# Layer 0's expert products on quadrants of TensorE, twelve chunks moved from the plain stream to indexed pairs, four groups' biases preset by ScalarE

## The chip, the cores and the metric

The program runs on the 8 cores of one Trainium2 chip. Four chunks of 64 tokens are computed, each by a pair of cores of which only the even one delivers a result; the odd one runs the same instructions on zeros, and its indexed loads are given indices out of range, so that they fetch nothing. The metric is the time of one execution on the device, in microseconds (us), of the slowest core; in the profile that is core 6. The kernel before took 718.56 us (median of 3 runs, 717.85 to 731.02).

## The reference, cut to what matters

Two layers. Layer 0 mixes tokens with a gated MLP (a projection to 2 x 3072, GELU, a layer norm of one half, a causal 128 x 128 mixing in 8 groups, a product, a projection back), layer 1 with attention in a sliding window. Behind each mixer stands the same retrieval of experts, which moves nearly all the bytes:

```
def peer_ffn(h, w_query, b_query, sub_keys, u_table, v_table):
    ...
    scores = jnp.einsum('thpd,hpnd->thpn', q, sub_keys).astype(jnp.float32)
    top_v, top_i = lax.top_k(scores, PEER_TOPK)
    ...
    expert = (ia * PEER_NKEYS + ib).reshape(T, PEER_HEADS * PEER_TOPK)
    gate = jax.nn.softmax(cand_v, axis=-1).astype(h.dtype).reshape(T, PEER_HEADS * PEER_TOPK)
    ...
        u_sel = jnp.take(u_table, eb, axis=0)
        v_sel = jnp.take(v_table, eb, axis=0)
        act = jax.nn.gelu(jnp.einsum('td,tkd->tk', xb, u_sel), approximate=False) * gb
        return jnp.einsum('tk,tkd->td', act, v_sel)
```

Each token has 8 heads x 16 = 128 experts, and each expert is a row of u and a row of v of 1024 float32 (8 KB in all) in a table of 16384.

## The kernel before, in words

An even core holds 128 tokens in its partitions in layer 0: its own 64 and the 64 before them, which layer 1's window needs. In layer 1 it holds its own 64 twice, with half of the features in each half of the partitions.

**The weights** come as 124 chunks of 128 x 1024 float32 (512 KB) in the order of use: 24 for v, 24 for u, 24 for the projection back, 16 for layer 0's queries, and 36 for layer 1 (attention's query, keys and values, its output, and the queries of the experts). They live in a ring `raw` of RAW = 18 chunks. The first FIRST = 18 chunks are loaded by SyncE's queue from `stream` (L401), one after the other; the others come by twos from `pairs`, by an indirect DMA that GpSimd issues (`pair`, L452 to 464, 1 MB each; on an odd core the index is out of range). A pair waits until its two places in the ring are used up.

**Layer 0's mixer.** For each of the first 72 chunks ScalarE makes a high part (`split_hi`, L523) and VectorE the rest (`split_lo`, L751); TensorE multiplies in three passes (`three`, L1167 to 1170). The v part goes in 6 groups of 4 chunks: three passes for the 128 tokens (`win_products`), then plain float32 products for 64 further tokens (`ext_group`, L1197), each group closed by a matmul that adds its bias (L1175 for the 128 tokens, L1204 for the 64). Group g needs a PSUM bank that `gelu_v` of group g-2 has read. `hT_lo`, one of the operands of the three passes, is made by VectorE (L780) in two halves at the start.

**The experts.** A slot is one expert of each token: GpSimd gathers 128 rows of 8 KB into the ring `uv` of 9 places (L484), VectorE forms the dot product of h and u (L926), ScalarE its GELU (L575), VectorE scales the identity by it and by the gate (`diag`, L947), and TensorE adds diag times v into PSUM. Layer 0 has 128 slots; a product there is two matmuls of 128 x 128 weights by 512 columns, one for each half of the features (L1341), each issued as two instructions, since the type is float32. Layer 1 has 64 slots, with weights of 128 x 64 that write the lower or the upper partitions (L1347). A gather waits until the slot that last used its place is done. The last 3 slots of a layer are gathered in halves, first the three u and then the three v (`gather_halves`, L439 to 450), so that a dot product can start before v has landed. Between the slots of layer 0 TensorE makes the other heads' query products (`QUERY_AT`).

**Between the layers** `add_and_turn` (L792) adds the two halves of PSUM to x, half by half, and turns them; then come attention, layer 1's queries, a top-16 search and the first gather of layer 1.

## Time and profile before

| | |
|---|---|
| time, median of 3 (range) | 718.56 us (717.85 to 731.02) |
| the profiled execution | 717.74 us; span 716.0 us on core 6 |
| spans of the cores that deliver (0, 2, 4, 6) | 712.6, 713.1, 715.0, 716.0 us |
| spans of the others (1, 3, 5, 7) | 661.4, 658.3, 655.4, 655.1 us |
| busy: TensorE, VectorE, GpSimd, ScalarE | 82%, 73%, 43%, 28% of the span |
| bytes moved by DMA | 277.68 MB, 388 GB/s over the span |
| first gather of layer 0, of layer 1 (issued) | 167.82 us, 543.20 us |

In the page, a row of a group gives the busy time of all its instructions and the mean of one, and then the idle time of the engine just before them with what ended most of it. A busy TensorE is not one at its peak, since the ends of its matmuls are modelled. The shares are means over stages that have different limits, so they are read stage by stage.

### The profile page before, as it was taken

The numbers are of one execution on the slowest core, as the hardware profiler recorded it, in microseconds if no ns is written. First come the engines' busy times: TensorE is split into PE (matmuls) and PEld (weight loads), VectorE is DVE, ScalarE is ACT, GpSimd is POOL, SyncE is SP. The second block draws the span as 40 slices with busy tenths as digits, with TensorE's granted clock in tenths as the row PEclk, the third lists the DMA queues.
The fourth block names the chain that finished last, engine by engine and source line by source line (L and its number), as shares of the span: only waits on it lengthen the run. The fifth ranks groups of instructions, "written<-read, shape, count | busy, mean of one in ns | idle before, by whom it ended". The sixth has DMA issues, their size and how long they took to land.

```text
span 716.0 us, 7082 instructions; the slowest of 8 cores (655.1 to 716.0 us)
## 1 busy us (share of the span) xinstructions
PE 586.6 (82%) x2104; PEld 282.6 (39%) x2104; DVE 524.4 (73%) x1233; ACT 200.8 (28%) x437; POOL 304.9 (43%) x259
## 2 busy tenths in 40 slices
PE   7999999994999999687777878878995776666666
PEld 4677777773555544232222222222553231110111
DVE  6575799977968787786969687666236879787564
ACT  4655687643131303020020202001222030202001
POOL 0122443324544455364544535446224456646340
PEclk9999999997999999999999999999998796857665
DMA  8999899988999999999999999999988999999994
GB/s 252 342 359 403 330 358 332 331 303 286 425 421 420 422 422 419 423 421 421 422 421 421 422 420 422 422 419 418 420 341 309 427 418 423 420 421 422 420 421 193
DMA packets 43749, 277.68 MB, mean 388 GB/s; under 512 B 5760, under 2 KB 6272, under 8 KB 12864
## 3 DMA queue, kind: packets, MB, share of 16 engines
q0 software_dynamic: 36224, 257.18, 88.4%
q1 hardware_dynamic: 7488, 20.07, 8.3%
q8 instruction: 16, 0.26, 0.1%
q14 instruction: 21, 0.17, 0.1%
HBM read 276.97 MB, written 0.26 MB: 387 GB/s over the span
## 4 chain that ended last, share of the span: by engine, by line
DMA 33%; PE 30%; DVE 21%; issue 9%; ACT 3%; POOL 2%; SPq 1%; DVEq 0%; POOLq 0%; ACTq 0%
DMA uv<-experts,expert 27%; PE ps L1341 7%; DVE gain L926 6%; PE ps L1197 3%; PE ps L1168 3%; DMA raw<-pairs,pair_row 3%; PE ps L1170 3%; PE ps L1169 3%; PE ps L1232 2%; PE ps L1347 2%; DVE w_lo L751 2%; DMA uv<-experts,expert_uv 2%; DMA raw<-stream 2%; DVE diag L947 2%; PE ps L1279 2%
## 5 line engine op out<-in xcount | busy, mean ns | idle before, releaser
L484 POOL DMA_INDIRECT uv<-experts,expert x186 | 227.3, 1222 | 239.4 <-PE ps L1341 138.3
L1341 PE MATMUL ps<-uv,diag 128*128 128x512 f32 x512 | 247.2, 613 | 57.7 <-DVE diag L947 55.8
L926 DVE CUSTOM_DVE_ANT_0 gain<-uv,h_sb 128x1024 f32<-128x1024 f32 x192 | 234.5, 1221 | 53.6 <-DMA uv<-experts,expert 53.2
L1341 PEld LDWEIGHTS ps<-uv,diag 128*128 128x128 f32 x512 | 90.0, 190 | 197.3 <-DVE diag L947 129.4
L575 ACT ACTIVATE act_v<-dot 128x1 f32<-128x1 f32 x192 | 38.8, 202 | 358.6 <-DVE dot L926 358.4
L1347 PE MATMUL ps<-uv,diag 128*64 128x512 f32 x256 | 98.0, 865 | 50.0 <-DVE diag L947 48.3
L462 POOL DMA_INDIRECT raw<-pairs,pair_row x53 | 63.2, 1193 | 140.1 <-PE ps L1197 55.6
L751 DVE TENSOR_TENSOR w_lo<-raw,w_hi 128x1024 fp32r<-128x1024 f32 x72 | 85.2, 1218 | 27.2 <-ACT w_hi L523 26.5
L523 ACT ACTIVATE w_hi<-raw 128x1024 fp32r<-128x1024 f32 x72 | 75.4, 1059 | 26.7 <-PE ps L1170 19.2
L947 DVE TENSOR_SCALAR diag<-ident,act_v,gate 128x128 f32<-128x128 f32 x128 | 45.0, 351 | 34.0 <-ACT act_v L575 34.0
L1347 PEld LDWEIGHTS ps<-uv,diag 128*64 128x64 f32 x256 | 16.4, 172 | 126.2 <-DVE diag L947 120.5
L1168 PE MATMUL ps<-w_hi,hT_hi 128*128 128x512 f32 x96 | 39.2, 409 | 3.2 <-DVE hT_lo L780 1.8
L1169 PE MATMUL ps<-w_lo,hT_hi 128*128 128x512 f32 x96 | 37.5, 391 | 0.0
L1170 PE MATMUL ps<-w_hi,hT_lo 128*128 128x512 f32 x96 | 37.5, 391 | 0.0
L947 DVE TENSOR_SCALAR diag<-token_sum,act_v,gate 128x64 f32<-128x64 f32 x64 | 20.5, 320 | 16.7 <-ACT act_v L575 16.7
L1232 PE MATMUL ps<-raw,hT 128*128 128x256 f32 x128 | 32.5, 381 | 0.1
L1232 PEld LDWEIGHTS ps<-raw,hT 128*128 128x128 f32 x128 | 23.3, 190 | 10.3 <-issue 7.7
L1168 PEld LDWEIGHTS ps<-w_hi,hT_hi 128*128 128x128 f32 x96 | 18.0, 187 | 12.7 <-DVE w_lo L751 3.8
L1197 PE MATMUL ps<-raw,hT_ext 128*64 128x256 f32 x192 | 22.0, 382 | 0.2 <-DVE hT_ext L989 0.2
L1170 PEld LDWEIGHTS ps<-w_hi,hT_lo 128*128 128x128 f32 x96 | 18.0, 188 | 4.0
L1168 PE MATMUL ps<-w_hi,usT_hi 128*128 128x512 f32 x48 | 19.4, 405 | 0.0
L1169 PEld LDWEIGHTS ps<-w_lo,hT_hi 128*128 128x128 f32 x96 | 18.0, 188 | 3.3
(225 smaller groups left out, 550.5 us busy)
## 6 DMA issues: line engine op xcount, KB each, us to landing
raw<-stream SPq DMA_DIRECT2D x18, 512.0 KB, 15.0
gb<-ln_gb SPq DMA_DIRECT2D x8, 384.0 KB, 7.4
uv<-experts,expert POOLq DMA_INDIRECT x186, 16.4
keys<-keys SPq DMA_DIRECT2D x2, 1024.0 KB, 9.2
raw<-pairs,pair_row POOLq DMA_INDIRECT x53, 9.4
ws_rows<-ws_rows SPq DMA_DIRECT2D x1, 768.0 KB, 24.0
x_sb<-x_win SPq DMA_DIRECT2D x1, 512.0 KB, 4.0
ws<-ws SPq DMA_DIRECT2D x1, 512.0 KB, 14.7
```

What stands on the lines that cost most here:

```text
L462: pool.indirect_dma_start(raw[:, n % RAW:n % RAW + 2, :].rearrange("p a d -> p (a d)"), None, a["pairs"], bass.IndirectOffsetOnAxis(pair_r ...
L484: pool.indirect_dma_start(uv[:, n % UV, :], None, a[f"experts{layer}"], bass.IndirectOffsetOnAxis(expert[:, s:s + 1], 0), bounds_check=EXP ...
L523: nc.scalar.activation(w_hi[:, n % RING, :], raw[:, n % RAW, :], ACT.Copy).then_inc(hi_done, 1)
L751: nc.vector.tensor_tensor(w_lo[:, n % RING, :], raw[:, n % RAW, :], w_hi[:, n % RING, :].bitcast(F32), ALU.subtract).then_inc(lo_done, 1)
L926: nc.vector.tensor_tensor_reduce(gain[:], uv[:, r, 0:D], h[:], 1.0, 0.0, ALU.mult, ALU.add, dot[:, s:s + 1]).then_inc(dot_done, 1)
L947: nc.vector.tensor_scalar(diag[:, (s0 + s) % DIAGS, 0:cols], spread, act_v[:, s:s + 1], gate[:, s:s + 1], ALU.mult, ALU.mult).then_inc(dia ...
L1168: nc.tensor.matmul(to, l_hi, r_hi, start=start, stop=False)
L1169: nc.tensor.matmul(to, l_hi, r_lo, start=False, stop=False)
L1170: return nc.tensor.matmul(to, l_lo, r_hi, start=False, stop=stop)
L1232: mm = nc.tensor.matmul(ps[:, 2 + u % 2, 0:HEAD_COLS], hT[:, c, :], raw[:, n % RAW, i * HEAD_COLS:(i + 1) * HEAD_COLS], start=c == 0, stop ...
L1341: mm = nc.tensor.matmul(ps[:, ACC + half, :], diag[:, at_diag, :], uv[:, r, D + half * HALF:D + (half + 1) * HALF], start=s == 0, stop=last)
L1347: mm = nc.tensor.matmul(ps[j * OWN:(j + 1) * OWN, OWN_ACC, 0:QUARTER], diag[:, at_diag, 0:OWN], uv[:, r, D + j * QUARTER:D + (j + 1) * QUA ...
```

## The change

- **FIRST = 6.** Chunks 6 to 17 are no longer loaded by SyncE's queue but by GpSimd's pairs 0 to 5. Since an odd core fetches nothing there, these places of the ring are zeroed first: chunks 6 to 8 by VectorE, as its first instruction, 9 to 11 and 12 to 17 by GpSimd. Pairs 0 to 2 are issued behind the first clearing, pairs 3 to 5 behind the second. The table of their indices (`pair_at`) is now the second load in SyncE's queue, and VectorE converts it before anything else of its work. `hT_lo` moves from VectorE to GpSimd, between the two triples of pairs. One further pair (chunks 88 and 89, the first of layer 1) is issued ahead of layer 0's gathers.
- **PRESET = 2.** For v's groups 2 to 5 ScalarE writes the bias into the PSUM bank (three instructions, `preset_v`) from rows that SyncE's queue loads broadcast (4 x 256 KB), and the matmuls accumulate on it; the two kinds of bias matmuls of these groups go. SyncE loads the layer norm's gains only after the last preset.
- **Layer 0's experts on quadrants.** A product becomes four matmuls with weights of 64 x 64: tokens b (lower or upper 64 partitions) by half of the features. The first half is written to the token's own partitions, the second to the other 64. For that x's second half is put into PSUM exchanged, once, by two matmuls with the identity, and is copied back exchanged by VectorE at the end of the layer. `diag` has 64 columns instead of 128.
- **Last halves.** The order u0 u1 u2 v0 v1 v2 becomes u0 u1 v0 u2 v1 v2.
- **Small ones.** In layer 1's slots 56 to 60 TensorE makes a matmul that nothing reads (WARM_END), two in slot 60. ScalarE loads the table for Exp after `own_query_out(0)` instead of before it.

```
-FIRST = RAW
+FIRST = 6
+
+ZERO_DVE = (6, 9)
+ZERO_POOL = ((9, 12), (12, 18))
...
+WARM_END = 8
...
+PRESET = 2
...
             sp.dma_start(x[:], a["x_win"]).then_inc(x_in[0], DONE)
+            sp.dma_start(pair_at[:], a["pair_at"]).then_inc(pair_at_in, DONE)
...
+            for g in range(PRESET, V_GROUPS):
+                sp.dma_start(bias_bc[:, g - PRESET, :], a["bias_rows"][ROW_V + g].partition_broadcast(P)).then_inc(
+                    bias_bc_in, DONE)
             sp.wait_ge(hi_done, LOADS_AFTER)
...
+            clear(*ZERO_POOL[0])
             pool.wait_ge(pair_row_done, 1)
-            for k in range(PAIRS_EARLY):
+            pool.wait_ge(pool_cleared, 1)
+            early = (ZERO_POOL[0][1] - FIRST) // 2
+            for k in range(early):
                 pair(k)
+            evict_hT_lo(0)
+            evict_hT_lo(1)
+            clear(*ZERO_POOL[1])
+            pool.wait_ge(pool_cleared, 2)
+            for k in range(early, PAIRS_EARLY):
+                pair(k)
+
+            pair(PAIRS_EARLY)
...
+            def preset_v(g):
+
+                bank = 4 + 2 * (g % 2)
+                act.wait_ge(v_gelu, 2 * (g - 1))
+                nc.scalar.activation(ps[:, bank, :], bias_bc[:, g - PRESET, :], ACT.Copy)
+                for j in range(2):
+                    rows = slice(j * EXT, (j + 1) * EXT)
+                    ins = nc.scalar.activation(ps[rows, bank + 1, 0:V_PIECE],
+                                               bias_bc[rows, g - PRESET, j * V_PIECE:(j + 1) * V_PIECE], ACT.Copy)
+                ins.then_inc(bias_set, 1)
...
+                    if k == N_MIX1 and half == 1:
+                        for b in range(COPIES):
+                            ins = nc.vector.tensor_copy(x[tokens(b), cut], ps[tokens(1 - b), ACC + half, :])
+                        ins.then_inc(x_added, 1)
...
+            seq.add(nc.vector.memset(raw[:, ZERO_DVE[0]:ZERO_DVE[1], :], 0.0))
+            seq.wait()
+            dve.wait_ge(pair_at_in, DONE)
+            nc.vector.tensor_copy(pair_row[:], pair_at[:]).then_inc(pair_row_done, 1)
...
+                        if s == 0:
+                            for b in range(COPIES):
+                                nc.tensor.matmul(ps[tokens(b), ACC + 1, :], ident[:, tokens(1 - b)], x[:, half_cut(1)],
+                                                 start=True, stop=False, skip_group_check=True)
                         for half in range(HALVES):
-                            mm = nc.tensor.matmul(ps[:, ACC + half, :], diag[:, at_diag, :],
-                                                  uv[:, r, D + half * HALF:D + (half + 1) * HALF], start=s == 0, stop=last)
+                            for b in range(COPIES):
+                                mm = nc.tensor.matmul(ps[tokens(b ^ half), ACC + half, :], diag[tokens(b), at_diag, 0:OWN],
+                                                      uv[tokens(b), r, D + half * HALF:D + (half + 1) * HALF],
+                                                      start=s == 0 and half == 0, stop=last, skip_group_check=True)
...
+                    elif SLOTS[1] - WARM_END <= s < SLOTS[1] - SPLIT:
+                        keep_busy(1 + (s == SLOTS[1] - SPLIT - 1))
...
-                if g >= 2:
-
-                    pe.wait_ge(v_gelu, 2 * (g - 1))
+                if g >= PRESET:
+
+                    pe.wait_ge(bias_set, g - PRESET + 1)
...
-                add_bias(ps[:, bank, :], ROW_V + g)
+                if g < PRESET:
+                    add_bias(ps[:, bank, :], ROW_V + g, stop=False)
```

How the instructions move, at three places. First GpSimd from its own first work on, before (the names in brackets are the semaphores that a row waits for; `x11` is a count of equal rows):

```order
L488 MEMSET eps 128x1
L490 MEMSET tail 128x512
L462 DMA raw<-pairs,pair_row 128x2048 [waits pe_done,pair_row_done]
L462 DMA raw<-pairs,pair_row 128x2048 [waits pe_done] x11
L462 DMA raw<-pairs,pair_row 128x2048 [waits lo_done] x23
L484 DMA uv<-experts,expert 128x2048 [waits first_done] x2
```

and with the change:

```order
L510 MEMSET eps 128x1
L512 MEMSET tail 128x512
L515 MEMSET raw 128x3072
L484 DMA raw<-pairs,pair_row 128x2048 [waits pool_cleared,pair_row_done]
L484 DMA raw<-pairs,pair_row 128x2048 x2
L520 ISA
L520 TENSOR_TENSOR hT_lo<-xT,hT_hi 128x512 [waits hT_hi_done] x2
L515 MEMSET raw 128x6144
L484 DMA raw<-pairs,pair_row 128x2048 [waits pool_cleared]
L484 DMA raw<-pairs,pair_row 128x2048 x2
L484 DMA raw<-pairs,pair_row 128x2048 [waits pe_done] x12
L484 DMA raw<-pairs,pair_row 128x2048 [waits lo_done] x24
```

Six pairs that wait for no product of TensorE stand ahead of all others, three of them ahead of `hT_lo`; the pairs that wait for `lo_done` are one more. Second, ScalarE around the first two groups of v, before:

```order
L523 ACTIVATE w_hi<-raw 128x1024
L612 ACTIVATE v_win<-ps 128x2x256
L614 ACTIVATE v_ext<-ps 128x256
L523 ACTIVATE w_hi<-raw 128x1024 x4
L612 ACTIVATE v_win<-ps 128x2x256
L614 ACTIVATE v_ext<-ps 128x256
```

and with the change:

```order
L565 ACTIVATE w_hi<-raw 128x1024
L654 ACTIVATE v_win<-ps 128x2x256
L656 ACTIVATE v_ext<-ps 128x256
L663 ACTIVATE ps<-bias_bc 128x512
L666 ACTIVATE ps<-bias_bc 64x256 x2
L565 ACTIVATE w_hi<-raw 128x1024 x4
```

Three writes of the bias stand behind the GELU of the group that last used the bank, ahead of the next four chunks' high parts. Third, TensorE in the first slots of layer 0, before:

```order
L1259 MATMUL ps<-keys,qT 128x128 x2
L1341 MATMUL ps<-uv,diag 128x512 x4
L1232 MATMUL ps<-raw,hT 128x256 x2
L1341 MATMUL ps<-uv,diag 128x512 x2
L1232 MATMUL ps<-raw,hT 128x256 x2
```

and with the change:

```order
L1407 MATMUL ps<-x_sb,ident 64x512 x2
L1411 MATMUL ps<-uv,diag 64x512 x8
L1297 MATMUL ps<-raw,hT 128x256 x2
L1411 MATMUL ps<-uv,diag 64x512 x4
L1297 MATMUL ps<-raw,hT 128x256 x2
```

Where a slot had two products of 128 tokens it has four of 64, and ahead of the first slot stand the two that put x's second half into PSUM.

## Rows read from the trace of the kernel before

**Rows 1.** Busy time by stage, core 6: length, five engines, granted clock, DMA share, GB/s.

```profile
0.00:25.00 25.00, 19.83 (x71) 11.75 (x71) 15.64 (x23) 14.05 (x19) 0.80 (x7) 1.00 0.89 278
25.00:75.00 50.00, 49.68 (x325) 34.82 (x324) 32.85 (x47) 26.45 (x32) 12.35 (x11) 1.00 0.95 352
100.00:150.00 50.00, 48.73 (x216) 35.78 (x215) 46.81 (x58) 33.56 (x38) 17.57 (x14) 1.00 0.96 345
195.00:245.00 50.00, 50.00 (x174) 30.17 (x173) 37.61 (x98) 14.38 (x44) 22.50 (x20) 1.00 1.01 421
245.00:475.00 230.00, 184.62 (x407) 69.04 (x405) 177.11 (x453) 35.09 (x119) 111.55 (x93) 1.00 1.01 421
520.00:555.00 35.00, 26.35 (x192) 15.80 (x192) 16.76 (x67) 9.80 (x21) 11.80 (x13) 0.88 0.84 323
640.00:690.00 50.00, 33.92 (x82) 5.21 (x80) 34.78 (x79) 6.83 (x24) 24.02 (x22) 0.67 1.01 422
```

**Rows 2.** Timeline of the start: start us, duration us, engine, line; in brackets the idle before.

```profile
0.81 0.53 POOL L490 MEMSET tail<- 128x512 f32 x1
7.07 12.05 SPq L401 DMA_DIRECT2D raw<-stream  x14
...
19.66 1.06 ACT L523 ACTIVATE w_hi<-raw 128x1024 fp32r<-128x1024 f32 x1 [0.79 <-DMA raw<-stream]
...
27.33 3.67 PE L1197 MATMUL ps<-raw,hT_ext 128*64 128x256 f32 x32 [0.23 <-DVE hT_ext L989]
30.29 1.13 POOL L462 DMA_INDIRECT raw<-pairs,pair_row  x1 [28.94 <-PE ps L1197]
```

**Rows 3.** A DMA issue of core 6: count, KB each, median us from issue to landing.

```profile
ws_rows<-ws_rows SPq DMA_DIRECT2D x1, 768.0 KB, 24.0
```

**Rows 4.** The same issue on core 7, whose pairs fetch nothing.

```profile
ws_rows<-ws_rows SPq DMA_DIRECT2D x1, 768.0 KB, 7.1
```

**Rows 5.** Timeline of the v stage: bias matmuls, their neighbours, and ScalarE's GELU.

```profile
30.83 0.60 PE L1204 MATMUL ps<-bias_rows,ident 128*64 128x256 f32 x4
31.26 3.62 PE L1197 MATMUL ps<-raw,hT_ext 128*64 128x256 f32 x32
31.48 0.60 ACT L612 ACTIVATE v_win<-ps 128x512 f32<-128x512 f32 x1 [5.02 <-PE ps L1204]
31.97 0.38 ACT L614 ACTIVATE v_ext<-ps 128x256 f32<-128x256 f32 x1
...
40.59 0.39 PE L1170 MATMUL ps<-w_hi,hT_lo 128*128 128x512 f32 x1
40.82 0.40 PE L1175 MATMUL ps<-bias_hl,own_sum_r 128*128 128x512 f32 x1
41.15 3.67 PE L1197 MATMUL ps<-raw,hT_ext 128*64 128x256 f32 x32
```

**Rows 6.** Timeline: matmuls on whole, half-wide and half-high arrays.

```profile
99.14 1.45 PE L1448 MATMUL ps<-v_win,ws 128*128 128x384 f32 x4
100.53 0.92 PE L1453 MATMUL ps<-v_ext,ws_ext 64*128 64x384 f32 x4
...
482.82 1.98 PE L1341 MATMUL ps<-uv,diag 128*128 128x512 f32 x4 [0.50 <-DVE diag L947]
...
688.03 1.08 PE L1347 MATMUL ps<-uv,diag 128*64 128x512 f32 x4 [0.94 <-DVE diag L947]
```

**Rows 7.** Timeline: the end of layer 0, attention's start, layer 1's queries, the end.

```profile
493.54 5.42 PE L1341 MATMUL ps<-uv,diag 128*128 128x512 f32 x12 [1.25 <-DMA uv<-experts,expert_uv]
...
510.95 1.99 PE L1557 MATMUL ps<-raw,hT 128*128 128x256 f32 x8 [0.49 <-DMA raw<-pairs,pair_row]
...
536.68 1.08 PE L1279 MATMUL ps<-raw,hT 128*64 128x256 f32 x8
537.07 1.28 ACT L707 ACT_TABLE_LOAD   x1
...
706.18 4.89 PE L1347 MATMUL ps<-uv,diag 128*64 128x512 f32 x12 [1.27 <-DMA uv<-experts,expert_uv]
```

More of the change, by code:

```diff
@@ L302, in build, with tokens @@
         SUMS = 3
+        def tokens(b):
+            return slice(b * OWN, (b + 1) * OWN)
         def half_cut(half):
@@ L441, in gather_halves, with v_half @@
                 slots = range(SLOTS[layer] - SPLIT, SLOTS[layer])
+                def v_half(i):
+                    n = SLOT0[layer] + slots[i]
+                    pool.indirect_dma_start(uv[:, n % UV, D:2 * D], None, rows, bass.IndirectOffsetOnAxis(
+                        expert_uv[:, i, 1:2], 0), bounds_check=2 * EXPERTS - 1, oob_is_err=False).then_inc(uv_in[n % UV], DONE)
                 for i, s in enumerate(slots):
@@ L498, in _ @@
             gather_halves(0)
-            for k in range(PAIRS_EARLY, PAIRS_IN):
+            for k in range(PAIRS_EARLY + 1, PAIRS_IN):
                 pair(k)
@@ L1087, in _ @@
                 unit_part(0, 0, part)
+            dve.wait_ge(token_sum_in, DONE)
             experts(0)
@@ L1373, in experts @@
                                 own_score(u)
-            def keep_busy(times):
-                for _ in range(times):
-                    nc.tensor.matmul(ps[:, 6, 0:QUARTER], ones[:].broadcast_to([P, P]), ones[:].broadcast_to([P, QUARTER]),
-                                     start=True, stop=True, skip_group_check=True)
             pe.wait_ge(consts_set, 2)
@@ L1491, in _ @@
             for half in range(HALVES):
-                add_bias(ps[:, ACC + half, :], ROW_OUT + half, start=True)
+                add_bias(ps[:, ACC + half, :], ROW_OUT + half, start=True, stop=False)
             for i in range(SG_GROUPS):
```

68 lines of the change are left out of this document (40 added, 28 removed).

## The prediction, on record before the changed kernel ran

> **What bounds the kernel now.** The spans of all cores come first: the four that deliver take 712.6 to 716.0 us, the others about 655 to 661, so only what an even core does counts; an odd one matters as far as it takes bandwidth. The second view is the busy time by stage [rows 1]. From 195 to 475 us, layer 0's experts, DMA is busy all the time at 421 GB/s, whether TensorE is full (50.00 of 50 us from 195 to 245) or not (184.62 of 230 after it). Layer 1's experts look the same, 422 GB/s from 640 to 690. So a slot costs its bytes: 128 rows of 8 KB are 1.05 MB, and 1.05 / 0.421 is 2.49 us. There only bytes count. Time can be won or lost in three places: ahead of layer 0's first gather, where TensorE is full (49.68 of 50 us from 25 to 75, 48.73 from 100 to 150) and DMA is below its rate (278 to 352 GB/s); between the layers, 323 GB/s from 520 to 555; and behind the last landing. Third comes the timeline of the start [rows 2]: ScalarE splits chunk 5 at 19.66 us, released by the chunk's landing, and the last group of products that waited so begins at 27.33; from then on TensorE is full.
>
> The sum is made against the profiled execution, 717.74 us (span 716.0 and 1.74 around it), 0.8 below the median of 718.56.
>
> **1. The start: chunks 4 and 5 against the pairs, +7.0 us.** Before, SyncE's queue has DMA to itself: its first 18 chunks come in the order of use, the last 14 issued from 7.07 on, and GpSimd's first pair is issued at 30.29 [rows 2]. Now GpSimd has pairs 0 to 2 (chunks 6 to 11, 3.15 MB) ready early. Its clearing of 3072 columns is six times the 512 of `tail` at 0.53, 3.2 us, and ends near 4.6; the indices are the queue's second load. I put the three issues between 5 and 9 us, the time at which chunks 2 to 5 are only being issued. What do two queues do to each other? The same load of SyncE's queue takes 24.0 us from issue to landing beside GpSimd's pairs [rows 3], and 7.1 us on the odd core, whose pairs bring nothing [rows 4]. So a pair in flight is not served behind the older loads; it takes a large share from them. Chunks 6 to 11, wanted later, come in the place of 4 and 5, wanted first, and TensorE takes chunks in order. If the three pairs are served wholly ahead of chunk 5, it is late by 3.15 / 0.421 = 7.5 us; if pairs 3 to 5 are ahead of it too, by 15.0. If the pairs got only what SyncE's queue leaves, it is not late. There is a gain to set against it: the odd core reads 6 chunks instead of 18, and the rate of the first 25 us, 278, could rise toward the 421 that one reader gets; the 3.7 MB from x's landing to chunk 5 would take 8.8 instead of 13.3 us, up to 4.5 us won. The ends are -4 and +15. I take 7.5, the three early pairs and no more, because GpSimd does `hT_lo` and clears 6144 columns (6.4 us) before it issues the next three, and 0.5 back because chunks 6 and 7 lie ready when 5 comes: +7.0. All of it passes on, since TensorE is full from there to the gathers [rows 1]. VectorE's own clearing and GpSimd's `hT_lo` lie in the time before chunk 2 and cost nothing beside it; if chunks came in time, they would cost some 0.5 us. The ISA row ahead of `hT_lo` has no counterpart in the trace: between 0 and some us, under the same cover.
>
> **2. Presets, -2.7 us.** The matmul of L1175 takes 0.23 (40.59 to 40.82), that of L1204 0.43 (30.83 to 31.26) [rows 5]; four groups lose both, 4 x 0.66. ScalarE gains three writes a group, at L612's and L614's price 0.60 + 2 x 0.38 = 1.4 us, beside a group of products for the 64 tokens of 3.6 us; ScalarE is busy for 26.45 of 50 us there [rows 1]. If the broadcast rows land late, TensorE waits in group 2: they stand behind chunk 5 in the queue, 1 MB, and would have to land more than 10 us after it.
>
> **3. Quadrants in the stage, 0.** TensorE's slot takes 1.98 us [rows 6] and the bytes 2.49. With four matmuls side by side a slot should take 1.08, as L1347's two side by side do. Nothing waits for that while DMA is full; the two matmuls that put x into PSUM, and the shorter `diag`, lie under the same cover. The ends are 0 and the second rival.
>
> **4. End of layer 0, -1.9 us.** The last three v halves land 1.25 us apart (0.52 MB each); TensorE takes 5.42 us for them from 493.54, to 498.96 [rows 7]. With 1.08 a slot it ends 1.08 behind the last landing, 493.54 + 2.5 + 1.08 = 497.1. The new order brings v0 forward and u2 back by 1.25 us, behind dot products that are queued anyway: 0. The exchanged copies by VectorE stand where it waits for the turned half: 0.
>
> **5. The pair moved ahead of the gathers, -0.9.** Its 2.49 us of bytes go where DMA is below its rate. What it gives back is what TensorE waited for later pairs: 0.49 at 510.95 [rows 7] and about as much before it. Between nothing and 2.49.
>
> **6. Table load, -0.6.** It occupied ScalarE from 537.07 to 538.35, while the first query's last products end at 537.76 [rows 7].
>
> **7. The end, -1.3.** Twelve matmul records from 706.18 take 4.89 us [rows 7] at half the clock. With WARM_END they should take 1.08 behind the last landing: 706.18 + 2.5 + 1.08 = 709.8 instead of 711.07.
>
> **8. The clock, +1.5.** In layer 1, with L1347, the granted clock is 0.67 of 2.4 GHz from 640 to 690, in layer 0 with L1341 it is 1.00 [rows 1]. TensorE will do in layer 0 what it does in layer 1 now, so layer 0 will end at a mixture of 1.2 and 2.4 GHz, and the work between the layers starts in it. Ends 0 (full clock) and 3; I take the middle: one slot's 0.90 (1.98 less 1.08) and as much of attention's first products.
>
> **Sum:** 7.0 - 2.7 - 1.9 - 0.9 - 0.6 - 1.3 + 1.5 = +1.1, so 718.8; I say 719. With step 1 between 4 and 15 this case runs from 715 to 728.
>
> **Rival A: the pairs do no harm at the start.** SyncE's early loads hold their place, or pairs 0 to 2 come later than I think, and the odd core's bandwidth is a gain. For it: the pairs are behind two clearings and a load of indices; against it [rows 3, 4]. Step 1 is then -1 instead of +7.0: 711, between 705 and 714.
>
> **Rival B: the quadrants are not side by side, and TensorE becomes the bound of layer 0.** A float32 product of 512 columns costs 0.90 us (the two that 1.98 has and 1.08 has not [rows 6]). Overlap is shown for two products that write different partitions of one bank (L1347), and for two that read different partitions and write different banks (L1453: 0.92 against L1448's 1.45). No row has two with different rows of the array into one bank, and a slot begins with just that pair. If only the two that differ in bank can go together, a slot is three steps, 2.70 us, above the 2.49 from which it decides: 128 x 0.21 = 27 us, 746 in all. If none overlap, 3.60: 142 us more, 861. The Trainium skill has a rule for it: the page TensorEngine Tiling (Array Packing), Restrictions and Gotchas, says that different row tiles cannot use the same PSUM bank at the same time. By that rule it is the 746; no run here shows it yet. Against it stands that the two products write different partitions of that bank, as L1347's do.
>
> **Chances.** The forecast 0.52, rival A 0.34, rival B 0.09, something else 0.05. The range of 706 to 730 leaves out rival B, a little of A's lower end and the rest: about 2 in 10. A difference from before counts beyond 2%, 14.4 us, that is below 704.2 or above 732.9. Faster 0.06 (A's end and the unknown), the same 0.84, slower 0.10 (B, and step 1 beyond its end).
>
> **What would show it.** Step 1: the wait of ScalarE's w_hi for `raw<-stream` at chunks 4 and 5, and L1197's successor beginning near 34 instead of 27.3; rival A has it at 27 or below. Step 2: no wait of TensorE for ScalarE in groups 2 to 5, and 9.2 us a group instead of 9.9 (31.26 to 41.15 [rows 5]). Step 3: 421 GB/s from 200 to 480 and eight records in about 1.1 us at full clock; B shows more than 2.5 us a slot and GB/s below 400. Step 4: x's first half added within 1.5 us of the last landing. Step 8: the granted clock in layer 0. The forecast is wrong if the first products for the 64 tokens begin before 30 us.

## The result: 12 us slower, and the profile after

The changed kernel takes 730.73 us (median of 4 runs, 726.08 to 733.98), the kernel before 719.17 beside it: 1.0162 times as long [1.009 to 1.0234]. Measured again (a1 below) it gave 728.12 and 1.0123 [1.0051 to 1.0195]. The forecast, 719 and no change, was too low by 12 us. The profiled execution is the fastest of the four: 726.08 us, span 724.3 on core 4, against 717.74.

The windows of core 4 come first, in the columns of [rows 1]:

```profile
0.00:25.00 25.00, 16.48 (x38) 8.99 (x38) 12.39 (x16) 8.18 (x12) 17.94 (x17) 0.93 0.87 267
25.00:75.00 50.00, 46.40 (x250) 33.06 (x252) 28.46 (x43) 30.73 (x43) 10.55 (x9) 0.86 0.79 296
195.00:245.00 50.00, 41.84 (x260) 18.19 (x253) 42.67 (x117) 11.28 (x38) 26.32 (x21) 1.00 1.01 422
245.00:475.00 230.00, 156.76 (x790) 33.12 (x789) 174.42 (x455) 39.04 (x126) 108.56 (x91) 0.72 1.01 421
520.00:555.00 35.00, 32.33 (x230) 21.42 (x230) 14.36 (x58) 10.95 (x31) 7.24 (x9) 1.00 0.88 350
640.00:690.00 50.00, 35.10 (x80) 5.11 (x76) 37.29 (x96) 6.93 (x24) 22.89 (x19) 0.61 1.01 421
```

Layer 0's experts run at the DMA rate they had before, 421 GB/s, with TensorE far from full (156.76 of 230 us, 184.62 before). What is new is the start: TensorE has 16.48 busy us of the first 25, where it had 19.83, and 46.40 of the next 50, where it was full. The timeline of the start, core 4 (answering [rows 2]):

```profile
6.89 1.14 POOL L484 DMA_INDIRECT raw<-pairs,pair_row  x1 [2.95 <-DVE pair_row L1008]
...
11.95 1.78 POOL L520 TENSOR_TENSOR hT_lo<-xT,hT_hi 128x512 fp32r<-128x512 f32 x1 [1.34 <-ACT hT_hi L581]
...
17.75 1.06 ACT L565 ACTIVATE w_hi<-raw 128x1024 fp32r<-128x1024 f32 x1 [3.89 <-DMA raw<-stream]
21.91 1.02 POOL L484 DMA_INDIRECT raw<-pairs,pair_row  x1 [0.79 <-POOL raw L515]
23.23 1.06 ACT L565 ACTIVATE w_hi<-raw 128x1024 fp32r<-128x1024 f32 x1 [3.81 <-DMA raw<-stream]
24.53 1.87 POOL L484 DMA_INDIRECT raw<-pairs,pair_row  x1 [0.30 <-issue]
29.16 1.06 ACT L565 ACTIVATE w_hi<-raw 128x1024 fp32r<-128x1024 f32 x1 [2.27 <-DMA raw<-stream]
32.94 2.95 ACT L565 ACTIVATE w_hi<-raw 128x1024 fp32r<-128x1024 f32 x3 [2.72 <-DMA raw<-stream]
42.43 3.67 PE L1261 MATMUL ps<-raw,hT_ext 128*64 128x256 f32 x32
```

The four rows of `w_hi` that wait for `raw<-stream` are chunks 2 to 5. Chunk 5 is split at 32.94 instead of 19.66, and the first products for the 64 tokens begin at 42.43 instead of 27.33. Pairs 0 to 2 are issued from 6.89, pairs 3 to 5 from 21.91 to 24.53, both triples ahead of chunks they should have followed.

With the waits came a lower clock. On core 4 TensorE stood for 2 to 3 us ahead of each of chunks 2, 3 and 4, and then (windows of core 4; the granted clock is the third number from the end):

```profile
30.00:35.00 5.00, 2.93 (x6) 1.82 (x6) 2.20 (x2) 2.28 (x4) 0.00 (x0) 0.50 1.02 417
35.00:40.00 5.00, 4.70 (x11) 3.77 (x12) 4.96 (x13) 3.43 (x4) 0.00 (x0) 0.50 0.43 167
```

0.50 is 1.2 GHz, where the kernel before has 1.00 (2.4 GHz) on all four cores from 15 to 45 us. From chunk 5's split to the first products for the 64 tokens it takes 9.49 us here, 7.37 to 8.44 before, and 6.91 on cores 2 and 6 of the changed kernel, whose clock is back at 0.98 and 1.00 from 35 to 40 us.

The DMA queues in two stretches of core 4 (packets, MB, share; q0 is GpSimd's, q1 SyncE's), 12 to 24 us and 24 to 36:

```profile
q0 software_dynamic: 387, 2.91, 70.0%
q1 hardware_dynamic: 427, 0.97, 30.5%
```

```profile
q0 software_dynamic: 461, 3.33, 66.5%
q1 hardware_dynamic: 667, 1.65, 34.9%
```

In the first stretch, with both queues full, they moved nearly the same number of packets, but GpSimd's carry three times the bytes. That is how the pairs overtook the chunks. (In the second GpSimd's queue is empty for a part.) The end of layer 0 and of the kernel, core 4 (answering [rows 7]):

```profile
503.33 3.05 PE L1411 MATMUL ps<-uv,diag 64*64 64x512 f32 x16 [0.55 <-DVE diag L1003]
507.84 1.09 PE L1411 MATMUL ps<-uv,diag 64*64 64x512 f32 x8 [1.47 <-DMA uv<-experts,expert_uv]
509.12 1.09 PE L1411 MATMUL ps<-uv,diag 64*64 64x512 f32 x8 [0.19 <-DMA uv<-experts,expert_uv]
510.24 0.69 DVE L856 TENSOR_TENSOR x_sb<-x_sb,ps 128x512 f32<-128x512 f32 x1 [1.79 <-PE ps L1411]
...
718.32 1.08 PE L1418 MATMUL ps<-uv,diag 128*64 128x512 f32 x4 [0.17 <-DMA uv<-experts,expert_uv]
721.88 0.35 SPq L450 DMA_DIRECT2D y<-h_sb  x1
```

Eight records take 1.09 us, and x's first half is added 1.12 us behind the last landing.

Line numbers differ from kernel to kernel. The table cuts the execution at five instructions of each delivering core's timeline: the first products for the 64 tokens (A), layer 0's first gather (B), x's first half added (C), layer 1's first gather (D), and the store of y (E). Means of four cores in us; for A the range too.

| kernel | median | A | A to B | B to C | C to D | D to E |
|---|---|---|---|---|---|---|
| before | 718.6 | 27.1 (26.0-27.8) | 140.5 | 330.3 | 44.2 | 169.5 |
| changed | 730.7 | 40.1 (38.0-42.4) | 138.2 | 329.4 | 42.3 | 169.5 |
| e1 18 chunks in SyncE's queue | 717.7 | 28.0 (27.6-28.4) | 144.3 | 329.7 | 42.6 | 168.9 |
| e2 pairs held for chunk 4 | 723.4 | 36.0 (35.3-36.7) | 138.2 | 329.3 | 42.3 | 169.0 |
| e3 before + the start | 730.5 | 37.7 (35.9-38.9) | 140.6 | 330.4 | 44.2 | 170.3 |
| e4 before + quadrants | 719.3 | 27.2 (26.4-27.9) | 140.5 | 330.8 | 44.0 | 170.4 |
| e5 rows of 8 KB | 729.6 | 39.3 (37.9-41.5) | 138.1 | 329.6 | 42.9 | 171.1 |
| e6 FIRST = 8, held | 715.6 | 29.4 (28.2-30.4) | 139.2 | 329.4 | 42.6 | 169.3 |
| e7 the same, VectorE's work back | 716.8 | 28.0 (27.1-28.9) | 140.8 | 329.4 | 42.6 | 171.6 |
| e8 e1 without presets | 715.8 | 27.6 (27.1-27.8) | 140.5 | 329.7 | 42.6 | 169.0 |
| e9 small loads first | 723.9 | 34.8 (34.2-35.3) | 138.2 | 330.2 | 42.6 | 170.9 |
| e10 FIRST = 10, held | 714.8 | 27.3 (26.5-27.8) | 138.3 | 330.7 | 43.3 | 169.4 |
| e11 FIRST = 12, held | 717.4 | 27.0 (26.7-27.2) | 140.8 | 329.9 | 42.6 | 169.1 |
| e12 e8, old order, no pair ahead | 720.5 | 27.2 (27.0-27.6) | 140.5 | 330.6 | 43.6 | 169.2 |

From before to changed: +13.0, -2.3, -0.9, -1.9, 0; the store of y is 7.8 us later in the mean of the cores, and the profiled execution 8.3.

### The profile page after: what moved, and what is told of

It reads as the page before. It is cut to its first block, busy times and chain, and to the rows that moved or that the text cites. A ratio compares the mean times of both kernels' runs of the same rounds, so it can differ in the third digit from the quotient of the medians.

```text
span 724.3 us, 8123 instructions; the slowest of 8 cores (643.3 to 724.3 us)
## 1 busy us (share of the span) xinstructions
PE 549.7 (76%) x2612; PEld 228.5 (32%) x2612; DVE 524.9 (72%) x1233; ACT 206.1 (28%) x449; POOL 321.9 (44%) x269
## 4 chain that ended last, share of the span: by engine, by line
DMA 37%; PE 27%; DVE 21%; issue 9%; POOL 2%; ACT 2%; SPq 1%; POOLq 0%; DVEq 0%; ACTq 0%
DMA uv<-experts,expert 30%; DVE gain L982 6%; DMA uv<-experts,expert_uv 4%; PE ps L1411 4%; DMA raw<-stream 3%; PE ps L1225 3%; PE ps L1261 3%; PE ps L1226 3%; PE ps L1227 3%; DVE w_lo L808 3%; PE ps L1418 2%; DVE diag L1003 2%; PE ps L1297 2%; PE ps L1344 2%; POOL uv L506 1%
## 5 line engine op out<-in xcount | busy, mean ns | idle before, releaser
L1411 PE MATMUL ps<-uv,diag 64*64 64x512 f32 x1024 | 191.9, 833 | 91.8 <-DVE diag L1003 89.7
L617 ACT ACTIVATE act_v<-dot 128x1 f32<-128x1 f32 x192 | 38.9, 203 | 381.7 <-DVE dot L982 381.5
L484 POOL DMA_INDIRECT raw<-pairs,pair_row x59 | 69.8, 1183 | 132.5 <-DVE w_lo L808 48.6
L1418 PE MATMUL ps<-uv,diag 128*64 128x512 f32 x256 | 92.8, 819 | 47.3 <-DVE diag L1003 46.1
L1411 PEld LDWEIGHTS ps<-uv,diag 64*64 64x64 f32 x1024 | 32.7, 165 | 235.0 <-DVE diag L1003 224.2
L1003 DVE TENSOR_SCALAR diag<-token_sum,act_v,gate 128x64 f32<-128x64 f32 x192 | 60.7, 316 | 42.3 <-ACT act_v L617 42.3
L1225 PE MATMUL ps<-w_hi,hT_hi 128*128 128x512 f32 x96 | 41.5, 432 | 9.2 <-DVE w_lo L808 9.2
L1226 PE MATMUL ps<-w_lo,hT_hi 128*128 128x512 f32 x96 | 39.5, 411 | 0.0
L1227 PE MATMUL ps<-w_hi,hT_lo 128*128 128x512 f32 x96 | 39.4, 410 | 0.0
L1297 PE MATMUL ps<-raw,hT 128*128 128x256 f32 x128 | 35.4, 404 | 0.1
L1225 PE MATMUL ps<-w_hi,usT_hi 128*128 128x512 f32 x48 | 19.4, 405 | 0.0
L1227 PE MATMUL ps<-w_hi,usT_lo 128*128 128x512 f32 x48 | 18.8, 391 | 0.0
```

The lines of the kernel that those rows point to most:

```text
L484: pool.indirect_dma_start(raw[:, n % RAW:n % RAW + 2, :].rearrange("p a d -> p (a d)"), None, a["pairs"], bass.IndirectOffsetOnAxis(pair_r ...
L1003: nc.vector.tensor_scalar(diag[:, (s0 + s) % DIAGS, 0:OWN], spread, act_v[:, s:s + 1], gate[:, s:s + 1], ALU.mult, ALU.mult).then_inc(diag ...
L1225: nc.tensor.matmul(to, l_hi, r_hi, start=start, stop=False, skip_group_check=True)
L1226: nc.tensor.matmul(to, l_hi, r_lo, start=False, stop=False, skip_group_check=True)
L1227: return nc.tensor.matmul(to, l_lo, r_hi, start=False, stop=stop, skip_group_check=True)
L1297: mm = nc.tensor.matmul(ps[:, 2 + u % 2, 0:HEAD_COLS], hT[:, c, :], raw[:, n % RAW, i * HEAD_COLS:(i + 1) * HEAD_COLS], start=c == 0, stop ...
```

## The experiments

Two theories stood first. **S**: the pairs take the bandwidth that the early chunks need; all else is a small gain. **H**: GpSimd itself is what is late at the start.

**e1, 18 chunks in SyncE's queue again.**

```
-FIRST = 6
+FIRST = RAW
+BIAS_AT = 9
...
-            seq.add(nc.vector.memset(raw[:, ZERO_DVE[0]:ZERO_DVE[1], :], 0.0))
...
-            clear(*ZERO_POOL[0])
...
-            clear(*ZERO_POOL[1])
...
+                if n == BIAS_AT:
+                    for g in range(PRESET, V_GROUPS):
```

> The changed kernel with the first 18 chunks in SyncE's queue again, no clearing of the ring and no early pairs; GpSimd keeps hT_lo, the broadcast bias rows stand behind chunk 9, all else is as changed. Theory S (the pairs take the bandwidth that chunks 2 to 5 need, and nothing else of the change costs time): the first products for the 64 tokens, which begin at 38.0 to 42.4 us on the four cores of the changed kernel and at 26.0 to 27.8 before, begin at 26 to 28.5, and the time is 718.6 less the 5.2 us that the changed kernel is shorter from there to the end (679.4 against 684.6, mean of four cores): 713, between 711 and 716. Rival H (GpSimd is what is late: hT_lo takes 1.9 us a half there against 0.68 on VectorE): the first products begin at 35 or later and the time is above 722.

717.68 us, ratio 0.9993 [0.996 to 1.0026]. The first products came at 27.6 to 28.4, as S said: with hT_lo still on GpSimd, H falls. But the time was outside S's range: A to B took 144.3 us instead of 138.2. What TensorE waited for on core 2 from 28 to 174 us (in all, times, longest), and ScalarE from 28 to 75:

```profile
PE ps L1218 <- DVE w_lo L803: 7.0, 5, 3.2
```

```profile
ACT w_hi L560 <- DMA raw<-stream: 13.8, 6, 4.3
```

The delay had moved: chunks 12 to 17, now with 1 MB of bias rows ahead of them, were still under way when GpSimd's ordinary pairs began.

**e2, the pairs held until chunk 4 has landed.**

```
             clear(*ZERO_POOL[0])
-            pool.wait_ge(pair_row_done, 1)
...
-                pair(k)
             evict_hT_lo(0)
             evict_hT_lo(1)
             clear(*ZERO_POOL[1])
+            pool.wait_ge(pair_row_done, 1)
             pool.wait_ge(pool_cleared, 2)
+            pool.wait_ge(raw_in[4], DONE)
+            for k in range(PAIRS_EARLY):
+                pair(k)
```

> The changed kernel, in which GpSimd does its two clearings and hT_lo first and then waits for the landing of chunk 4 before it issues the first of the six pairs; FIRST stays 6. Theory S: only the order of the bytes was wrong. Chunks 2 to 5 have the bandwidth to themselves and land as before or sooner, the first products for the 64 tokens begin at 25 to 29 us, and the time is 710 to 716. Rival H, or any cost of the six chunks coming from GpSimd's queue as such (odd cores, clearings, issue): they begin at 33 or later, and the time is above 720. If chunks 6 and 7 are the next to be late, there is an idle time of TensorE between 22 and 30 us of the size by which it misses 25 to 29.

723.44 us, 1.0055 [1.002 to 1.009]; first products at 35.3 to 36.7. ScalarE and GpSimd on core 4:

```profile
21.05 1.06 ACT L562 ACTIVATE w_hi<-raw 128x1024 fp32r<-128x1024 f32 x1 [0.84 <-DMA raw<-stream]
21.70 2.12 POOL L484 DMA_INDIRECT raw<-pairs,pair_row  x1 [0.99 <-POOL raw L515]
...
28.32 2.01 ACT L562 ACTIVATE w_hi<-raw 128x1024 fp32r<-128x1024 f32 x2 [6.21 <-DMA raw<-pairs,pair_row]
```

Chunk 5 is in time (21.05), and yet S's numbers are missed; both fall where the rival had them. What is late is chunk 6, the last case in the expectation: its pair was issued at 21.70, behind the second clearing, and ScalarE waited 6.21 us for it. TensorE stood still for 2.7 us until it came. That is less than the 6.5 by which the first products miss S's 29 on this core; the granted clock around its waits is 0.66 as well (20 to 25 and 30 to 35 us), and the rest is not taken apart. So the order of the bytes is one part, and with FIRST = 6 and the pairs held, chunks 6 and 7 are on a path of 6.6 us from issue to use.

**e3, the kernel before with the start alone** (FIRST, clearings, table first, hT_lo on GpSimd; six pairs early), with the lines of the change:

```
-FIRST = RAW
+FIRST = 6
...
+            clear(*ZERO_POOL[0])
             pool.wait_ge(pair_row_done, 1)
+            pool.wait_ge(pool_cleared, 1)
...
+            evict_hT_lo(0)
+            evict_hT_lo(1)
```

> The kernel before with the start of the change alone: FIRST = 6, the clearings, the table of indices loaded and converted first, hT_lo on GpSimd, three early pairs and then three more. Theory S: the first products for the 64 tokens begin 11 to 15 us later than before, at 37 to 43, and the time is 718.6 plus as much: 729 to 735. Rival H and any theory in which another part of the change is what costs time: below 722.

730.49 us, 1.0144 [1.0082 to 1.0206], first products at 35.9 to 38.9, partly ahead of S's 37 to 43. In its time the start alone costs what the whole change costs. It is 10.6 us late here and 13.0 in the whole change, which also loads the broadcast bias rows; whether they are the 2.4 us between, no run shows.

**e4, the kernel before with the quadrants alone**, with the lines of the change:

```
-                cols, spread = ((P, ident[:]), (OWN, token_sum[:, 0:OWN]))[layer]
+                spread = token_sum[:, 0:OWN]
...
+                                mm = nc.tensor.matmul(ps[tokens(b ^ half), ACC + half, :], diag[tokens(b), at_diag, 0:OWN],
```

> The kernel before with the quadrants alone: four matmuls a slot in layer 0, x's second half exchanged, diag with 64 columns. Theory S: from the first gather to x's first half added it takes 329.5 us as in the changed kernel or up to 0.7 more, since the order of the last halves is the old one (330.4 before); the granted clock falls to 0.7 from 245 to 475 us; the time is between 716 and 719. Rival K (the lower clock costs what the shorter slot gives back, and more between the layers): 719 to 723. The second rival of the prediction (quadrants not side by side) would have 746.

719.3 us, 0.9998 [0.9973 to 1.0024]; the granted clock from 245 to 475 us is 0.67 on core 2, DMA 421 GB/s. Neither S's 0.9 nor K's cost is there: B to C 330.8, C to D 44.0, both as before within the scatter of the cores. Why the 0.9 is missing, step 4 below shows.

**e5 and e9, what the shares go by.** Theory **R**: the two queues take turns packet by packet. Against it, **T**: GpSimd's queue comes first, or the shares go by bytes. e5 gives SyncE's chunks 2 to 5 rows of 8 KB:

```
+                elif n % 2 == 0:
+                    sp.dma_start(raw[:, n:n + 2, :], a["stream"][n // 2]).then_inc(raw_in[n], DONE)
```

> The changed kernel, in which SyncE's queue loads chunks 2 and 3 as one transfer whose rows are 8 KB, and chunks 4 and 5 as another (their layout in DRAM is that of the pairs); the pairs stay early. Theory R (the two queues are served packet by packet in turn, so a queue's share goes with the size of its packets): beside the pairs' 8 KB, SyncE's chunks now have half of the rate instead of a third, both queues' packet counts stay equal, chunk 5 lands at 25 to 28 us instead of 31 to 33, the first products for the 64 tokens begin at 33 to 37 us instead of 38 to 42, and the time is 4 to 6 us below that of the changed kernel: 722 to 728. Rival T (the early pairs have what they need whatever the other queue's packets are, because GpSimd's queue comes first or because the shares go by bytes): no change, 38 to 42 us and 728 to 733.

729.58 us, 1.0134 [1.0089 to 1.0179], first products at 37.9 to 41.5: T's numbers, not R's. The queues on core 4 from 12 to 24 us:

```profile
q0 software_dynamic: 393, 2.94, 67.4%
q1 hardware_dynamic: 401, 1.18, 30.3%
```

The counts are equal, as R has it, but SyncE's packets are still 2.9 KB in the mean (1.18 MB / 401): between the chunks stand three loads with rows of 2 KB and 512 B, and each of those small packets waits for a turn as well. So e9 moves these three, and no byte of a chunk:

```
+            sp.dma_start(x_ext[:], a["x_ext"]).then_inc(x_in[1], DONE)
+            sp.dma_start(bias_rows[:], a["bias_rows"]).then_inc(bias_rows_in, DONE)
+            sp.dma_start(token_sum[:], a["token_sum"]).then_inc(token_sum_in, DONE)
             for n in range(FIRST):
```

> The changed kernel with three loads of SyncE's queue moved: the 64 tokens (256 KB, 128 rows of 2 KB), bias_rows (the same) and token_sum (64 KB, rows of 512 B) now stand ahead of chunk 0, where before the first two chunks, and the first four, stood ahead of them. Theory R (the queues take turns by packets): beside the pairs these 384 small packets cost SyncE's queue as many turns as three chunks of 128 packets do, though they are 0.58 MB and three chunks 1.57. Ahead of the pairs they cost 2 us and no turns, so chunk 5 lands 4 to 10 us sooner, at 22 to 28 us, the first products for the 64 tokens begin at 30 to 36 us, and the time is 720 to 727. Rival T2 (the shares go by bytes): SyncE's queue brings the same bytes up to chunk 5, which lands when it did, at 31 to 33, first products at 38 to 42, time 728 to 733.

723.86 us, 1.0065 [1.0042 to 1.0088], first products at 34.2 to 35.3. Core 4, the queues from 12 to 24 us and ScalarE's chunk 5 (with 6 and 7):

```profile
q0 software_dynamic: 371, 2.78, 63.7%
q1 hardware_dynamic: 374, 1.36, 33.5%
```

```profile
28.25 2.97 ACT L563 ACTIVATE w_hi<-raw 128x1024 fp32r<-128x1024 f32 x3 [0.51 <-DMA raw<-stream]
```

Chunk 5, with the same bytes ahead of it, is split at 27.6 us in the mean of the cores, against 32.0 in the changed kernel, and the counts are 371 and 374. T falls in both its forms: the counts are equal, and the same bytes came sooner. The shares go by packets. The Trainium skill says so (DMA: Bandwidth & Descriptors, Queues, rings and completion order): a DMA engine goes round the queues that have work, a packet at a time. The trace agrees, with these counts; how many rows one turn takes, they don't show.

**e6 and e7, FIRST = 8, pairs held until the bias rows have landed.** e7 also gives VectorE hT_lo back, clears all places by GpSimd and converts the table late.

```
-FIRST = 6
+FIRST = 8
...
+            pool.wait_ge(bias_bc_in, (V_GROUPS - PRESET) * DONE)
             for k in range(PAIRS_EARLY):
```

> The changed kernel with FIRST = 8, so that SyncE's queue brings both groups that the first products for the 64 tokens wait for, and with GpSimd waiting for the broadcast bias rows, which stand last in SyncE's queue, before it issues the five pairs 8 to 17. Theory S: nothing then stands in the way of chunks 0 to 7, the first products for the 64 tokens begin at 26.5 to 29 us, the way from there to the first gather stays at 138.2 us, since the bias rows land at some 26 us and the first pair at some 32, before group 2 needs either; the time is 713 (710 to 717). Rival U (what is won at the start is lost behind it, as with 18 chunks in SyncE's queue, because TensorE then waits for chunks 8 to 17): first products as early, but 142 us or more from there to the first gather, and 717 or more.

> The same as the kernel with FIRST = 8, with hT_lo on VectorE again, no clearing on VectorE (GpSimd clears places 8 to 17), and the table of indices loaded behind chunk 3 and converted late, as before the change. Theory S: chunk 0 is split 0.5 to 0.9 us sooner, as before the change (8.66 to 8.98 us against 9.41 to 10.29), and as much of it as is not waiting for chunks 4 to 7 passes on: the time is between equal and 1 us below the kernel with FIRST = 8. If hT_lo on GpSimd is a cost of its own, it is 2 us or more below.

715.56 us, 0.9982 [0.996 to 1.0003], and 716.81, 0.998 [0.9963 to 0.9997]. e6 is in S's range for the time; its first products come up to 1.4 us later than hoped, and A to B is 1.0 us longer. e7 missed S: its median is 1.25 above e6's, not below, though the ratios are the same. Its first products come 1.4 us sooner than e6's, but A to B is 1.6 longer, so its first gather comes no sooner (168.8 us against 168.6). In both chunk 8, the first behind the wait for the bias rows, is split at the same time (33.2 us in the mean of e6's cores, 33.8 of e7's).

**e8, e1 without presets** (all biases by matmuls, no broadcast rows).

```
-PRESET = 2
+PRESET = 6
...
-                        preset_v(i // PER_GROUP + 1)
...
-                    pe.wait_ge(bias_set, g - PRESET + 1)
+                    pe.wait_ge(v_gelu, 2 * (g - 1))
```

> The kernel with 18 chunks in SyncE's queue, and without the presets: all six groups have their bias by matmuls as before the change, and the 1 MB of broadcast bias rows is not loaded; quadrants, order of the last halves and the small parts are as changed. Theory V (in the kernel with 18 chunks it was these bytes that put chunks 11 to 16 behind GpSimd's pairs): from the first products for the 64 tokens to the first gather it takes 140.5 us as before the change, against 142.9 to 145.8 with the presets and 18 chunks; the time is 714 to 716. Rival W (the chunks 10 to 17 come late for another reason, such as the pairs issued at 31 us): 142.9 or more, 717 or more.

715.82 us, 0.9974 [0.9951 to 0.9996]; A to B 140.5, as V said: in e1 it was the 1 MB for the presets. They are worth 2.3 us where their bytes find room and cost 3.8 (144.3 - 140.5) where they don't.

**e10 and e11, FIRST = 10 and 12**, hT_lo and the table as before the change, clearing at once at the start, the pairs held for the bias rows (10) or chunk 11 (12). Of e10:

```
-FIRST = 6
+FIRST = 10
-ZERO_DVE = (6, 9)
-ZERO_POOL = ((9, 12), (12, 18))
+ZERO_DVE = (10, 12)
+ZERO_POOL = ((12, 18),)
...
+            pool.wait_ge(bias_bc_in, (V_GROUPS - PRESET) * DONE)
```

> The changed kernel with FIRST = 10, the four early pairs held until the broadcast bias rows have landed, hT_lo on VectorE and the table of indices loaded and converted as before the change, and the clearing done at once at the start, 2 places by VectorE and 6 by GpSimd. Theory S: chunks 8 and 9 no longer come behind the wait, so the GELU of group 0 is at 31 to 32.5 us (32.9 to 36.3 with FIRST = 8), the way from it to the first gather is 134.0 us as in the changed kernel, and the rest 541.2: the time is 711 to 714. Rival X (the odd cores stop loading only at some 28 us, and 16 places of the bus are as full as with 18 chunks): GELU of group 0 later than 33, 715 or more.

> The same with FIRST = 12: the three early pairs are held until chunk 11 has landed, the broadcast bias rows stand behind chunk 9, GpSimd clears 6 places at the start and VectorE none. Theory S: as with 10, 711 to 714, and TensorE never waits for w_lo between the first products for the 64 tokens and 60 us. Rival X: the bias rows' 1 MB and two chunks more at 0.35 MB a microsecond put the last two chunks at 31 to 33 us and the preset behind 32: 714 to 717.

e10: 714.75 us, 0.9947 [0.9919 to 0.9975], **the lowest of all, and the only one well below the kernel before**: the intervals of e7 and e8 end just below 1, the others' do not. 0.5% is a small gain. On core 6 the GELU of group 0 runs at 31.36 and the first pair is issued at 30.39, ahead of group 2's need:

```profile
30.39 1.13 POOL L484 DMA_INDIRECT raw<-pairs,pair_row  x1 [23.88 <-issue]
31.15 3.62 PE L1257 MATMUL ps<-raw,hT_ext 128*64 128x256 f32 x32
31.36 0.60 ACT L642 ACTIVATE v_win<-ps 128x512 f32<-128x512 f32 x1 [4.70 <-PE ps L1265]
```

Its median is 0.8 above S's range: in half of its timed runs the last core is 3 to 10 us behind the first (below). e11, 717.36, 0.9971 [0.9942 to 1.0001], is X's case, 0.4 above its range: pairs from 33 to 35.5 us, A to B 138.2 to 143.7.

**e12, e8 with the old order of the last halves and no pair ahead of the gathers.**

```
-                    if i:
-                        v_half(i - 1)
-                v_half(SPLIT - 1)
...
-            pair(PAIRS_EARLY)
```

> The kernel without presets and with 18 chunks in SyncE's queue, in which two more parts are undone: the last halves come in the old order (u0 u1 u2 v0 v1 v2), and no pair is issued ahead of layer 0's gathers. Theory Y: the order is worth what the changed kernel is shorter from the first gather to x's first half added (329.5 against 330.4 us), and the pair ahead is worth what it is shorter from there to layer 1's first gather (42.3 against 44.2): 330.3 to 330.9 and 43.6 to 45, the time 2 to 3 us above the kernel without presets, 717 to 719. Rival Z: the first comes from the quadrants and the second from the table load moved, which both remain: 329.5 and 42.3, 715 to 716.

720.45 us, 1.0017 [0.9987 to 1.0047]. B to C 330.6 against e8's 329.7, C to D 43.6 against 42.6: Y's two intervals, 0.9 for the order and 1.0 for the pair. Each rests on one profile, and the cores of e12 spread from 329.1 to 331.5 and from 42.4 to 45.5. The time is above Y's: here too the last core is often 4 to 9 us behind the first in the timed runs.

**a1 to a3, the changed kernel in further profiles**, for the 4.6 us between the profiled execution and the median (no line is edited).

> The changed kernel once more, unchanged, for the 4.6 us by which its median (730.7) lies above its profiled execution (726.1). Theory S2 (the start alone spreads, since the turns of the two queues fall differently in each execution and on each core): in further profiles the stages behind the start take 138.2, 329.4, 42.3 and 169.5 us on every core, and a core that ends late began the first products for the 64 tokens late, up to 47 us. Rival L (the last transfers of a layer land late on single cores): the first products begin at 38 to 43 us, and a core that ends late has 332 us or more in layer 0 or 174 or more in layer 1. The median is 728 to 732 by both.

> The same kernel, a further profile: as above. By S2 the sum of the stages behind the start is 679 to 680 us on all four cores; by L it is above 682 on at least one core of those that end above 725.

> The same kernel, a further profile: as above. By S2 the sum of the stages behind the start is 679 to 680 us on all four cores; by L it is above 682 on at least one core of those that end above 725.

728.12 us (median of 4), 728.95 and 729.61. First products begin between 35.6 and 42.3 us on the twelve cores, A to B is 138.1 to 138.2 on all, B to C 328.9 to 331.4. D to E is 168.6 to 168.8 on six cores and 172.5 to 176.1 on the other six. The core that ends last in a3, core 2, had begun at 38.5 (its D to E: 176.1). Its last dot products:

```profile
699.51 1.26 DVE L982 CUSTOM_DVE_ANT_0 gain<-uv,h_sb 128x1024 f32<-128x1024 f32 x1 [0.66 <-DMA uv<-experts,expert]
703.48 1.23 DVE L982 CUSTOM_DVE_ANT_0 gain<-uv,h_sb 128x1024 f32<-128x1024 f32 x1 [2.12 <-DMA uv<-experts,expert]
708.80 1.23 DVE L982 CUSTOM_DVE_ANT_0 gain<-uv,h_sb 128x1024 f32<-128x1024 f32 x1 [3.50 <-DMA uv<-experts,expert]
713.67 1.22 DVE L982 CUSTOM_DVE_ANT_0 gain<-uv,h_sb 128x1024 f32<-128x1024 f32 x1 [3.05 <-DMA uv<-experts,expert]
```

Up to 699.5 the gathers land every 2.49 us, then 4.0, 5.3 and 4.9 us apart, though DMA has less to move. So S2, the start alone, falls, and L holds: the start spreads by some 6 us, and last transfers land late on single cores. The slowest of four cores takes the worst of both. **Why** they land late is open. None of the four cores in the profile before has it, 6 of 16 in the four profiles of the change, and 3 of 48 in e1 to e12 (e5, e7, e9); one more, in e10, is late at the end of layer 0 (332.9 us from B to C). No kernel here isolates the cause.

## Why the prediction was wrong, step by step

**Step 1, the start: +7.0 forecast, +13.0 measured** (mean of the cores), +10.6 for it alone (e3). The mechanism, chunks behind the pairs, was right (the prediction had 4 and 5; chunks 2 and 3 were late too); the term was mis-sized. The sentence that failed is "the three early pairs and no more, because GpSimd does `hT_lo` and clears 6144 columns (6.4 us) before it issues the next three". It did (the clearing took 5.22 us, not 6.4, and hT_lo 1.78 and 2.02), but chunk 4 was still to come when pairs 3 to 5 were issued, since the first three pairs had slowed the chunks so much. A delay made room for the next. The prediction's 15.0, all six pairs ahead of chunk 5, is the size of what came: 13.3 us between the two rows of chunk 5. The prediction read from [rows 3, 4] that the pairs take "a large share" and did not ask which. With equal counts, as e9 has them, rows of 8 KB get 2/3 beside rows of 4 KB, 4/5 beside 2 KB, 16/17 beside 512 B (an estimate from the sizes), and three loads of such small rows stood between the chunks.

Of the 13.0 us, 12.6 stand at chunk 5 already (split at 32.0 in the mean, 19.4 before). Behind it cores 2 and 6 win 0.6 and 0.8, since chunks 6 and 7 lay ready (0.5 was forecast), and cores 0 and 4, at a granted clock of 0.50 to 0.70 from 30 to 40 us, lose 1.8 and 1.0; the sum has no clock at this place. The gain set against it, the odd core's bandwidth, came late if it came: 324 GB/s in all from 12 to 24 us, 415 from 24 to 36, when the damage was done. The forecast's own test, first products before 30 or near 34, failed on the far side: 38.0 to 42.4.

**Step 2, presets: -2.7** (its 4 x 0.66 is 2.6)**, measured -2.3** (A to B), and groups 9.26 us apart. What stood there as a remark, that the broadcast rows must land in time, is a cost of bytes wherever DMA is full (e1).

**Step 3, quadrants: 0, measured 0** (e4: 0.9998). Rival B falls: eight records, two pairs of which use different rows of the array and one bank, take 1.09 us at full clock. The rule of the Trainium skill (TensorEngine Tiling (Array Packing), Restrictions and Gotchas), by which different row tiles cannot use one bank at the same time, would have 2.70 us; where the two products write different partitions of the bank, this trace does not agree with it.

**Step 4, end of layer 0: -1.9, measured -0.9.** The last slot does end 1.12 us behind its landing. But the sum compared the ends of TensorE's work (498.96 and 497.1), and x's first half is added as soon as its own products are done. Before, on core 6, and in e4, core 6:

```profile
498.14 0.69 DVE L800 TENSOR_TENSOR x_sb<-x_sb,ps 128x512 f32<-128x512 f32 x1 [2.61 <-PE ps L1341]
```

```profile
494.01 4.32 PE L1355 MATMUL ps<-uv,diag 64*64 64x512 f32 x24 [1.27 <-DMA uv<-experts,expert_uv]
498.38 0.69 DVE L808 TENSOR_TENSOR x_sb<-x_sb,ps 128x512 f32<-128x512 f32 x1 [2.50 <-PE ps L1355]
```

From the landing that the prediction worked out (496.04) 1.12 us lead to 497.2, which is 1.0 sooner than 498.14, not 1.9. And in e4 not even that comes: the three slots take 4.32 us from the first landing, since the granted clock is 0.64 there, and 0.50 in the 4 us before. With the old order (e4, e12) x's first half follows the last landing by 1.12 us on one core of four each, at full clock in the last 2.5 us, and by 1.7 to 2.8 on the others; with the new one it does so by 1.12 to 1.13 on all four cores of the changed kernel and of e8, and on 9 of the 12 in a1 to a3. So it is the new order, put at 0, that brings the gain out on most cores, and the lower clock, put at the stage behind, costs its time here.

**Steps 5 and 6, the pair ahead and the table: -1.5, measured -1.9**; the pair is 1.0 of it (e12, e8), near the 0.9 forecast, as far as one profile of each shows.

**Step 7, the end: -1.3, measured -0.7** from the last landing to the store (4.76 on core 6 before, 4.25 in the mean; 3.56 on all cores now). In D to E nothing of it is left in this profile: the last landing is 0.6 us later behind D than before, which no run explains. e1, e2, e8 and e12, with the new end, have 168.9 to 169.2 from D to E, e3 and e4, with the old one, 170.3 and 170.4.

**Step 8, the clock: +1.5, measured 0 between the layers.** The granted clock fell as forecast (0.72 from 245 to 475 us), and on the four cores it is 0.76 to 0.90 in the last 10 us before C. But from C to D it is 1.00 on all four, where it was 0.96 to 1.00 before, and e4, with the low clock alone, has 44.0 us from C to D against 44.2. (The 0.88 of [rows 1] and the 1.00 above, from 520 to 555 us, don't cover the same work: layer 1's gathers begin at 543 in the one and 552 in the other.) Where the low clock does cost time is ahead of C (step 4) and at the start (step 1).

**What the sum left out** are the 4.6 us between the profiled execution and the median: it was made for one core of one execution, and the metric is the slowest of four. In the timed runs of the changed kernel the last of the four ends 3.6 to 10.9 us behind the first; in the 35 of the kernel before beside e10 the median of this gap is 2.1. The uneven start is one part. In a1 to a3 the core that ends last is each time one whose last gathers land late (172.5, 173.3 and 176.1 us from D to E), and the cause of that is open.

Rival A (pairs harmless) had a third of the chance; e3 shows it wrong, though the rows spoke against it already. The right forecast by its own bounds was the upper end: with 15 for step 1 the sum is 726.8, near the profiled execution (726.08) and 3.9 below the median.

## What to carry to other kernels

When a second queue is started early, count packets, not bytes, and count the small loads that stand in the older queue: here each small row cost a turn beside a row of 8 KB. A transfer that is wanted later should be held by the landing of what is wanted first, with the last items before the hand-over left in the older queue (e10, with FIRST = 10, the pairs held and hT_lo back on VectorE, turned 1.6% slower into 0.5% faster). A delay estimated from "only the first few are ahead" must be checked against the issue time of the next few, moved by that same delay.
